# A hybrid decoder layer on eight cores: first weights asked for together, first gates inside the first step, and a sample's two matmul pairs put on groups of the array

## The chip, the cores and the metric

One Trainium2 chip, all eight cores. Each core runs the same program on its own data: one prompt sequence of 2048 positions (the batch of 8 is split over the cores) and 16 of the 128 sample rows. Cores don't talk to each other. The metric is device time in microseconds (us) of the slowest core.

## The reference, cut to what matters

One layer is computed for the prompt and, with the same weights, for one new token of each of 128 samples.

```python
xn = rms_norm(x);  z = xn @ w_in          # q | k | v | g | gu | gv | a_ret | a_gm
# retention, 4 heads, key dim 256, value dim 512, chunks of 128 positions
scores = einsum('bthd,bshd->bhts', qc, kc) * intra_decay
o = einsum('bhts,bshv->bthv', scores, vc) + einsum('bthd,bhdv->bthv', qc, state) * q_decay
new_state = chunk_decay * state + einsum('bthd,bthv->bhdv', kc * k_decay, vc)
branch_ret = (silu(g) * head_rms(o)) @ w_ret_o
...
m = sigmoid(a_ret) * branch_ret + sigmoid(a_gm) * branch_gm;  x = x + m @ w_o
x = x + SwiGLU(rms_norm(x));  y = rms_norm(x)
```

For a sample the retention is one position long: its state (256 x 512 per head, read from memory) is scaled by the head's gamma, the outer product of its k and v is added, the result is stored, and its output is q times that new state. Sixteen samples and four heads make 64 such states per core, 512 KB each.

## The kernel before, in words

The program is written by hand for the five engines, each with its own list of instructions and semaphores between them. It has stages: retention (to about 590 us), then the branch projections, the merge and the feed-forward part. The change touches the retention stage alone.

**The prologue.** SP asks for the 16 sample rows and the constants, the prompt's first three tiles of 128 rows, a norm gain and the rotary table (`cs_load(0)`). GpSimd (POOL) asks for the weights, 2 MB each in float32 and 1 MB as bf16 in SBUF: `load_q(0)` (q and k of head 0, two transfers into slot 0, semaphore `d_w[0]`), `load_v(0)` (slot 1) and `load_g(0)` (slot 2). POOL asks for q/k once the constants are there (`d_cst`), for v once q/k has landed, and for g once v has landed. SP holds back x tiles 4 to 8 (`x_load`) until q/k has landed. TensorE transposes the first four tiles of normed x (`xn_t`, L288) between groups of 30 idle matmuls (L406), computes q and k of the first 400 columns (`qk_pair`, L310, 16 matmuls each), v of chunk 0 (`v_proj(0)`, L317), the samples' v and their k transposed (`sample_v`, L317 and L341), transposes tiles 4 to 6 and computes the gate of chunk 0 (`g_proj(0)`, L317).

**The step.** Then 64 steps n follow, head h = n // 16 and chunk c = n % 16. One step on TensorE is, in this order: the scores (L447, 2 matmuls of 128 columns); the transposes of k (L456, 2); `v_proj(n+1)` (8 matmuls of 512 columns, L317); scores times v (L469); q times state (L474, 2); the state's increment (L480, 2); in 10 steps of most heads a `qk_pair` for the next block (16 matmuls, L310), which follows the pattern of `qk_slot`; `g_proj(n+1)` (8, L317); the output of sample n-1 (`sample_o`, L400, 2 matmuls with 16 output rows); the increment of sample n's state (L509, 2 matmuls with 16 contracted rows). Head 0's steps also transpose one more tile of x (L288), up to tile 16. I call a step **long** if it has a `qk_pair` and **short** if it has none.

**What ties the engines.** v and g of all chunks go through one PSUM bank (2): `v_proj` waits until ScalarE has taken the last gate out (`g_ev`, Silu, L741), `g_proj` until ScalarE has taken v out (`v_ev`, L734). The k transposes share bank 6 with the output, so L456 waits for `go_ok`, set by VectorE's L1109, which is behind ScalarE's square (L826) and POOL's two small operations (L1325, L1328). The sample's new state is VectorE's L1028 (bank 4 and 5, from L509; semaphore `sst`), and L480 of the same step writes banks 4 and 5 again, so it waits for `sst`. ScalarE scales the transposed k (L812, `kd_ok`), for which L469 waits. At c = 0 ScalarE takes the samples' v and k out (L802, L807). At c = 1 of heads 1 to 3 the last head's samples are finished: ScalarE squares their output in bank 3 (L752), POOL makes the factor, VectorE multiplies by the gate (`sample_gate`, L1037).

**The two sample pairs.** The lines to follow in the code are these:

```python
ins = eng.matmul(PS[0:NS, 3, :], qsel[:, hf, b, :], SDb[n % 2][:, hf, :],
                 start=(b == 0 and hf == 0), stop=(b == NCH - 1 and hf == 1))
...
ins = eng.matmul(PS[:, 4 + hf, :], ksel[n % 2][0:NS, hf * 128:(hf + 1) * 128], vbs[0:NS, :], start=True, stop=True)
```

In the first, hf = 0, 1 are the two halves of the key dimension, summed in one PSUM region of 16 partitions. In the second they are the two halves of the state, written into two banks from the same 16 rows.

## Time and profile before

| what | value |
|---|---|
| time, median of the runs | 1545.62 us |
| time of the profiled execution | 1542.79 us |
| its span (core 6, the slowest of 8: 1535.7 to 1541.2) | 1541.2 us |
| mean granted TensorE clock of the cores | 0.986 to 0.988 |
| TensorE busy | 1476.0 us (96%), 8110 matmuls |
| VectorE busy | 706.9 us (46%) |
| ScalarE busy | 522.7 us (34%) |
| POOL busy | 237.8 us (15%) |
| chain that ended last, by engine | PE 91%, DMA 4%, ACT 2%, issue 1%, DVE 1%, POOL 1% |
| moved by DMA | 163.07 MB, mean 106 GB/s |

The profile is one execution, shown for its slowest core. Matmuls overlap: one of 512 columns is recorded as about 380 ns long, but the next starts after about 215 ns, so a pair is recorded as 0.60 us. PE is TensorE's matmuls, PEld its weight loads, DVE VectorE, ACT ScalarE. The granted clock is in parts of full speed (2.4 GHz): 0.50 is its lower level, 1.2 GHz.

### The profile page before, as it was taken

The page shows a single profiled execution, that of the slowest core. Times are in us where ns is not written, and L with a number is a line of the kernel's source. Part 1 is how long each engine was busy: PE and PEld are TensorE (multiplying, and loading weights), DVE is VectorE, ACT ScalarE, POOL GpSimd, SP SyncE. Part 2 cuts the span into 40 slices and gives each one's busy share as a digit, 9 for nine tenths or more (in the row PEclk, how much of TensorE's full clock was granted, in tenths as well). Part 3 has the DMA queues.
Part 4 walks back from the last instruction along what each step waited for, and adds up shares of the span by engine and source line. Part 5 has one row for each costly group of instructions (what it writes and reads, how often), then busy time and mean ns, then how long its engine had stood idle before and what let it go on. Part 6 is the DMA issues. An engine that isn't in the chain of part 4 may idle for free.

```text
span 1541.2 us, 23650 instructions; the slowest of 8 cores (1535.7 to 1541.2 us)
## 1 busy us (share of the span) xinstructions
PE 1476.0 (96%) x8110; PEld 741.8 (48%) x8110; DVE 706.9 (46%) x850; ACT 522.7 (34%) x913; POOL 237.8 (15%) x442
## 2 busy tenths in 40 slices
PE   5499999999999999999999889999999999999997
PEld 4244444444444445555555445555554555455543
DVE  3177666666766662111156654465224222322246
ACT  2267455555455562111334511145110111011122
POOL 2133222222212221000133300011000000000011
PEclk9699999999999999999999999999999999999999
DMA  8589679969977888050310083154052331230013
GB/s 177 110 202 235 173 174 213 212 173 192 217 194 185 209 186 182 1 82 1 57 29 1 1 139 55 12 153 102 9 76 34 55 56 17 39 55 1 0 67 154
DMA packets 136853, 163.07 MB, mean 106 GB/s; under 512 B 39264, under 2 KB 94944, under 8 KB 136736
## 3 DMA queue, kind: packets, MB, share of 16 engines
q1 hardware_dynamic: 85248, 114.89, 26.7%
q0 software_dynamic: 51488, 46.66, 22.6%
q8 instruction: 68, 1.11, 0.3%
q14 instruction: 49, 0.40, 0.1%
HBM read 155.63 MB, written 44.17 MB: 130 GB/s over the span
## 4 chain that ended last, share of the span: by engine, by line
PE 91%; DMA 4%; ACT 2%; issue 1%; DVE 1%; POOL 1%; SPq 0%; POOLq 0%; ACTq 0%; DVEq 0%
PE PS L317 15%; PE PS L702 11%; PE PS L687 10%; PE PS L691 10%; PE PS L378 7%; PE PS L310 7%; PE PS L643 4%; PE PS L366 4%; PE PS L606 4%; PE PS L547 3%; PE PS L600 3%; DMA W<-w_in 3%; PE PS L561 3%; PE PS L400 2%; PE PS L509 2%; PE PS L480 2%
## 5 line engine op out<-in xcount | busy, mean ns | idle before, releaser
L317 PE MATMUL PS<-W,XT 128*128 128x512 bf16 (+1 forms) x1088 | 260.3, 383 | 25.2 <-DMA W<-w_in 24.7
L1250 DVE TENSOR_TENSOR MT<-PS,TM 128x384 bf16<-128x384 f32 (+2 forms) x110 | 64.7, 588 | 238.6 <-PE PS L691 235.1
L954 ACT ACTIVATE TM<-PS 128x384 f32<-128x384 f32 (+2 forms) x110 | 56.6, 515 | 346.2 <-PE PS L687 284.8
L687 PE MATMUL PS<-XT,W 128*128 128x384 bf16 (+2 forms) x880 | 171.5, 338 | 0.3 <-ACT XT L942 0.3
L691 PE MATMUL PS<-XT,W 128*128 128x384 bf16 (+2 forms) x880 | 171.5, 338 | 0.0
L317 PEld LDWEIGHTS PS<-W,XT 128*128 128x128 bf16 (+1 forms) x1088 | 102.1, 98 | 137.6 <-issue 35.8
L702 PE MATMUL PS<-W,MT 128*128 128x512 bf16 (+1 forms) x748 | 162.3, 379 | 0.0
L310 PE MATMUL PS<-XT,W 128*128 128x384 bf16 (+2 forms) x640 | 118.2, 338 | 3.4 <-DVE MT L1014 2.1
L691 PEld LDWEIGHTS PS<-XT,W 128*128 128x128 bf16 x880 | 86.1, 98 | 67.4
L687 PEld LDWEIGHTS PS<-XT,W 128*128 128x128 bf16 x880 | 85.9, 98 | 67.5 <-issue 0.7
L378 PE MATMUL PS<-GT,W 128*128 128x384 bf16 (+2 forms) x640 | 118.2, 338 | 0.0
L1325 POOL TENSOR_TENSOR stat<-stat,cstt 128x1 f32<-128x1 f32 (+1 forms) x119 | 23.8, 200 | 601.7 <-ACT TM L826 297.2
L702 PEld LDWEIGHTS PS<-W,MT 128*128 128x128 bf16 (+1 forms) x748 | 72.3, 97 | 89.7 <-issue 2.6
L1102 DVE SCALAR_TENSOR_TENSOR TM<-TM,PS 128x1024 f32<-128x1024 f32 x60 | 73.2, 1219 | 68.1 <-PE PS L480 68.1
L1259 DVE TENSOR_TENSOR GT<-PS,GT 128x1024 f32<-128x1024 f32 x48 | 58.8, 1225 | 75.6 <-PE PS L702 75.6
L310 PEld LDWEIGHTS PS<-XT,W 128*128 128x128 bf16 x640 | 62.5, 98 | 55.8 <-issue 3.9
L741 ACT ACTIVATE TM<-PS 128x512 bf16<-128x512 f32 x64 | 38.2, 597 | 146.0 <-PE PS L317 146.0
L1057 DVE TENSOR_TENSOR MT<-PS,TM 128x384 bf16<-128x384 f32 (+2 forms) x40 | 23.5, 588 | 136.9 <-PE PS L378 136.9
L378 PEld LDWEIGHTS PS<-GT,W 128*128 128x128 bf16 x640 | 62.6, 98 | 49.2
L1028 DVE SCALAR_TENSOR_TENSOR MT<-MT,PS 128x1024 f32<-128x1024 f32 x64 | 77.5, 1211 | 1.6 <-PE PS L509 1.4
L600 PE MATMUL PS<-XT,W 128*128 128x384 bf16 (+2 forms) x320 | 63.5, 342 | 7.4 <-DVE MT L1177 7.4
L1328 POOL TENSOR_TENSOR stat<-stat,mhalf 128x1 f32<-128x1 f32 (+1 forms) x119 | 66.4, 558 | 17.1 <-POOL stat L1325 0.2
(119 smaller groups left out, 1889.7 us busy)
## 6 DMA issues: line engine op xcount, KB each, us to landing
MT<-st_in SPq DMA_DIRECT2D x64, 512.0 KB, 5.6
rss<-MT SPq DMA_DIRECT2D x64, 512.0 KB, 3.9
W<-w_in POOLq DMA_DIRECT2D x16, 1024.0 KB, 13.2
W<-w_ffn_in POOLq DMA_DIRECT2D x10, 1024.0 KB, 14.4
GT<-xp SPq DMA_DIRECT2D x16, 512.0 KB, 9.6
TM<-xp SPq DMA_DIRECT2D x16, 512.0 KB, 3.6
...
```

The lines of the kernel that those rows point to most:

```text
L310: ins = eng.matmul(PS[:, u, 0:e - a], w[:, kc, kk * 256 + u * 128:kk * 256 + (u + 1) * 128], XT[:, kc, a:e], start=(kc == 0), stop=(kc == 7))
L317: ins = eng.matmul(PS[0:e - a, bank, :], XT[:, kc, a:e], w[:, kc, :], start=(kc == 0), stop=(kc == 7))
L366: ins = eng.matmul(PS[:, ba, 0:e - a], w[:, kc, fl * 128:(fl + 1) * 128], XT[:, kc, a:e], start=(kc == 0), stop=(kc == 7))
L378: ins = eng.matmul(PS[:, br, 0:e - a], w[:, kc, fl * 128:(fl + 1) * 128], GT[:, kh * 8 + kc, a:e], start=(kh == 0 and kc == 0), stop=(kh = ...
L600: ins = eng.matmul(PS[:, ba, 0:e - a], w[:, kc, fl * 128:(fl + 1) * 128], XT[:, kc, a:e], start=(kc == 0), stop=(kc == 7))
L687: ins = eng.matmul(PS[:, pr[0], 0:e - a], w[:, kc, (fl % 4) * 128:(fl % 4 + 1) * 128], XT[:, kc, a:e], start=(kc == 0), stop=(kc == 7))
L691: ins = eng.matmul(PS[:, pr[1], 0:e - a], w[:, kc, (fl % 4) * 128:(fl % 4 + 1) * 128], XT[:, kc, a:e], start=(kc == 0), stop=(kc == 7))
L702: ins = eng.matmul(PS[0:e - a, pr[j], :], MT[:, kc, a:e], w[:, kc, :], start=(kc == 0), stop=(kc == nk - 1))
L1028: STT(out=SD[n % 3], in0=SD[n % 3], scalar=GAM[n // NCH], in1=PS[:, 4:6, :], op0=ALU.mult, op1=ALU.add).then_inc(sst, 1)
L1102: STT(out=S, in0=S, scalar=CD[h], in1=PS[:, 4:6, :], op0=ALU.mult, op1=ALU.add).then_inc(s_up, 1)
L1250: TT(out=MT[:, un[2], a:e], in0=PS[:, pr[1], 0:e - a], in1=SL[gi % 3][:, 0:e - a], op=ALU.mult).then_inc(f_done, 1)
L1328: eng.tensor_tensor(out=st, in0=st, in1=mhalf[0:p, :], op=ALU.pow).then_inc(s_out, 1)
```

## The change

It has four parts.

1. POOL asks for q/k, v and g of head 0 one right after the other, ahead of every wait; it also clears a small buffer (`ksv`) first. SP holds x tiles 4 to 8 back until x tile 3 has landed, and no longer until q/k has.
2. The transposes of tiles 4 to 6 and `g_proj(0)` move from the prologue into step 0: the tiles behind the state's increment, the gate in front of `g_proj(1)`. The order in which v and g use bank 2 follows that (v 0, v 1, g 0, g 1), and ScalarE's and VectorE's lists move alike.
3. `sample_o` writes the first half's product to PSUM partitions 0 to 15 and the second's to 32 to 47, so to two column groups of the array. The sum of the halves becomes work of its own: ScalarE copies the upper rows to SBUF (`o_copy_s`), VectorE adds (`sample_sum`), and square and gate read the sum from SBUF. `sample_gate` moves behind VectorE's gating of chunk 1. This is once per head.
4. The increment's second matmul takes its rows from partitions 32 to 47, so another row group. ScalarE therefore makes two copies each of the samples' v and k (once per head), and POOL's selection per step (`ksel`) works on 48 rows of 128 and no longer on 16 rows of 256.

```diff
-    ksel = [view(TMf, 24064 + 512 * i, [256], BF16) for i in range(2)]
-    ksv = view(TMf, 25088, [256], BF16); qsel = view(TMf, 25600, [2, 16, 16], BF16)
+    ksel = [view(TMf, 24064 + 256 * i, [128], BF16) for i in range(2)]
+    ksv = view(TMf, 25088, [128], BF16); qsel = view(TMf, 25600, [2, 16, 16], BF16)
+    sos = view(TMf, 26624, [DV], F32)
...
             for hf in range(2):
-                ins = eng.matmul(PS[0:NS, 3, :], qsel[:, hf, b, :], SDb[n % 2][:, hf, :],
-                                 start=(b == 0 and hf == 0), stop=(b == NCH - 1 and hf == 1))
+                ins = eng.matmul(PS[32 * hf:32 * hf + NS, 3, :], qsel[:, hf, b, :], SDb[n % 2][:, hf, :],
+                                 start=(b == 0), stop=(b == NCH - 1), tile_position=(0, 32 * hf))
...
-        for i in range(4, XAHEAD):
-            if due(xt_ev, i - 1):
-                eng.wait_ge(xt_ev, i - 1)
-            xn_t(i, 6 + i % 2)
-        g_proj(0)
...
+            if n == 0:
+                if due(scm_ok, 1):
+                    eng.wait_ge(scm_ok, 1)
+                xn_t(4, 7)
+                xn_t(5, 3)
+                if due(xt_ev, 5):
+                    eng.wait_ge(xt_ev, 5)
+                xn_t(6, 7)
...
+            if n == 0:
+                g_proj(0)
             if n + 1 < N:
                 g_proj(n + 1)
...
             for hf in range(2):
-                ins = eng.matmul(PS[:, 4 + hf, :], ksel[n % 2][0:NS, hf * 128:(hf + 1) * 128], vbs[0:NS, :], start=True, stop=True)
+                r = 32 * hf
+                ins = eng.matmul(PS[:, 4 + hf, :], ksel[n % 2][r:r + NS, :], vbs[r:r + NS, :], start=True, stop=True, tile_position=(r, 0))
...
+        def o_copy_s(h):
+            if due(so_full, 16 * (h + 1)):
+                eng.wait_ge(so_full, 16 * (h + 1))
+            if due(gos_ok, h):
+                eng.wait_ge(gos_ok, h)
+            eng.copy(out=sos[0:NS, :], in_=PS[32:32 + NS, 3, :]).then_inc(so_hi, 1)
...
-                eng.copy(out=vbs[0:NS, :], in_=PS[0:NS, 0, :]).then_inc(vs_ev, 1)
+                eng.copy(out=vbs[0:NS, :], in_=PS[0:NS, 0, :])
+                eng.copy(out=vbs[32:32 + NS, :], in_=PS[0:NS, 0, :]).then_inc(vs_ev, 1)
...
+            TT(out=sos[0:NS, :], in0=PS[0:NS, 3, :], in1=sos[0:NS, :], op=ALU.add).then_inc(so_sum, 1)
...
-        if due(mh_ok, 1):
-            eng.wait_ge(mh_ok, 1)
+        load_q(0)
+        load_v(0)
+        load_g(0)
+        if due(mh_ok, 2):
+            eng.wait_ge(mh_ok, 2)
         if due(d_cst, 48):
             eng.wait_ge(d_cst, 48)
-        load_q(0)
-        for i in range(4):
+        for i in range(XAHEAD):
             rstd(i, trow(i), i % 4, eps0, x_sq, x_ve, x_rs)
-        if due(d_w[0], 32):
-            eng.wait_ge(d_w[0], 32)
-        load_v(0)
...
-        if due(d_w[1], 16):
-            eng.wait_ge(d_w[1], 16)
-        load_g(0)
...
-            eng.tensor_scalar(out=ksel[n % 2][0:NS, :], in0=ksv[0:NS, :], scalar1=eye[:, c:c + 1], scalar2=None, op0=ALU.mult).then_inc(ksel_ok, 1)
+            eng.tensor_scalar(out=ksel[n % 2][0:48, :], in0=ksv[0:48, :], scalar1=eye[:, c:c + 1], scalar2=None, op0=ALU.mult).then_inc(ksel_ok, 1)
...
         cs_load(0)
-        if due(d_w[0], 32):
-            eng.wait_ge(d_w[0], 32)
+        if due(d_x[3], 16):
+            eng.wait_ge(d_x[3], 16)
         for i in range(4, NXB):
             x_load(i)
```

The change moves instructions at three places of which the prediction speaks. The first is TensorE from the first v projection to the end of step 0, before (L310 is `qk_pair`, L317 with 128 rows v or g of a chunk and with 16 rows the samples' v, L341 their k transposed, L288 `xn_t`, L447 to L509 the step as above):

```order
L317 MATMUL PS<-W,XT 128x512 x8
L317 MATMUL PS<-W,XT 16x512 x8
L341 MATMUL PS<-identt,MT 16x128 x2
L288 MATMUL PS<-identt,GT 128x128 x24
L317 MATMUL PS<-W,XT 128x512 x8
L447 MATMUL PS<-MT 128x128 x2
L456 MATMUL PS<-identt,MT 128x128 x2
L317 MATMUL PS<-W,XT 128x512 x8
L469 MATMUL PS<-TM 128x512
L480 MATMUL PS<-TM 128x512 x2
L310 MATMUL PS<-XT,W 128x384 x16
L288 MATMUL PS<-identt,GT 128x128 x8
```

The same place after the change, with its line numbers (L319 is L317 before, L354 L341, L455 L447, L461 L456, L474 L469, L485 L480, L290 L288, L312 L310, L528 L509):

```order
L319 MATMUL PS<-W,XT 128x512 x8
L319 MATMUL PS<-W,XT 16x512 x8
L354 MATMUL PS<-identt,MT 16x128 x2
L455 MATMUL PS<-MT 128x128 x2
L461 MATMUL PS<-identt,MT 128x128 x2
L319 MATMUL PS<-W,XT 128x512 x8
L474 MATMUL PS<-TM 128x512
L485 MATMUL PS<-TM 128x512 x2
L290 MATMUL PS<-identt,GT 128x128 x24
L312 MATMUL PS<-XT,W 128x384 x16
L290 MATMUL PS<-identt,GT 128x128 x8
L319 MATMUL PS<-W,XT 128x512 x16
```

The 24 transposes now stand behind the first state increment, and the 8 matmuls that need the g weights moved from in front of the first scores to behind the first `qk_pair`, where they stand with the 8 of `g_proj(1)`.

The second place is POOL's queue in the prologue, before (L1304 is `load_w`, L1325 and L1328 the two operations of `rstd`):

```order
L1267 MEMSET mhalf 128x1
L1304 DMA W<-w_in 128x8x256 x2
L1325 TENSOR_TENSOR stat<-stat,cstt 16x1
L1328 TENSOR_TENSOR stat<-stat,mhalf 16x1
L1325 TENSOR_TENSOR stat<-stat,cstt 128x1
L1328 TENSOR_TENSOR stat<-stat,mhalf 128x1
L1325 TENSOR_TENSOR stat<-stat,cstt 128x1
L1328 TENSOR_TENSOR stat<-stat,mhalf 128x1
L1325 TENSOR_TENSOR stat<-stat,cstt 128x1
L1328 TENSOR_TENSOR stat<-stat,mhalf 128x1
L1304 DMA W<-w_in 128x8x512
```

and after the change (L1318 clears `ksv`, L1355 is `load_w`):

```order
L1317 MEMSET mhalf 128x1
L1318 MEMSET TM 48x128
L1355 DMA W<-w_in 128x8x256 x2
L1355 DMA W<-w_in 128x8x512 x2
L1376 TENSOR_TENSOR stat<-stat,cstt 16x1
L1379 TENSOR_TENSOR stat<-stat,mhalf 16x1
```

All four transfers of weights are now issued ahead of the first `rstd`.

The third place is VectorE at c = 1 of head 1 (of 2 and 3 alike), before (L1073 masks the scores, L1028 is the sample's state, L1084 `qsel`, L1037 `sample_gate`, L1102 the prompt's state, L1109 the gated output, L1013 to L1021 the rotary part):

```order
L1073 SCALAR_TENSOR_TENSOR TM<-PS,cstt 128x128
L1028 SCALAR_TENSOR_TENSOR MT<-MT,PS 128x1024
L1084 TENSOR_TENSOR TM<-MT,d16t 128x256 x2
L1037 SCALAR_TENSOR_TENSOR TM<-PS,stat,TM 16x512
L1102 SCALAR_TENSOR_TENSOR TM<-TM,PS 128x1024
L1109 SCALAR_TENSOR_TENSOR TM<-PS,stat,TM 128x512
L1013 TENSOR_TENSOR MT<-PS,TM 128x2x384
```

and after (L1117, L1067, L1133, L1149, L1156, L1052 are the same operations; L1072 is `sample_sum`, L1083 `sample_gate`):

```order
L1117 SCALAR_TENSOR_TENSOR TM<-PS,cstt 128x128
L1067 SCALAR_TENSOR_TENSOR MT<-MT,PS 128x1024
L1072 TENSOR_TENSOR TM<-PS,TM 16x512
L1133 TENSOR_TENSOR TM<-MT,d16t 128x256 x2
L1149 SCALAR_TENSOR_TENSOR TM<-TM,PS 128x1024
L1156 SCALAR_TENSOR_TENSOR TM<-PS,stat,TM 128x512
L1083 SCALAR_TENSOR_TENSOR TM<-TM,stat 16x512
L1052 TENSOR_TENSOR MT<-PS,TM 128x2x384
```

One operation on 16 rows is new in front of `qsel`, and the gate moved behind L1109 (now L1156).

## Rows read from the trace of the kernel before

**Rows 1.** Busy time of each engine in a stretch; clock, DMA share and GB/s last.
```profile
330.00:457.00 127.00, 127.00 (x647) 55.36 (x647) 86.29 (x107) 67.27 (x118) 31.18 (x54) 1.00 0.88 196
```

**Rows 2.** Timeline of the start: start, length (us), engine, line, what, [idle before].
```profile
25.05 2.87 PE L310 MATMUL PS<-XT,W 128*128 128x400 bf16 x16 [1.24 <-DMA W<-w_in]
...
30.07 2.87 PE L310 MATMUL PS<-XT,W 128*128 128x400 bf16 x16 [2.14 <-DVE MT L1014]
...
48.80 5.54 PE L317 MATMUL PS<-W,XT 128*128 128x512 bf16 x16 [15.86 <-DMA W<-w_in]
...
66.12 3.57 PE L317 MATMUL PS<-W,XT 128*128 128x512 bf16 x8 [8.80 <-DMA W<-w_in]
...
77.77 0.60 PE L509 MATMUL PS<-TM 16*128 16x512 bf16 x2
```

**Rows 3.** Busy time by stretch at the start, columns as in the first group.
```profile
2.00:24.00 22.00, 14.86 (x182) 14.31 (x182) 5.04 (x4) 9.02 (x13) 4.89 (x10) 1.00 0.91 173
26.00:51.00 25.00, 6.99 (x34) 3.22 (x32) 8.29 (x10) 2.30 (x4) 1.98 (x5) 0.69 0.97 247
```

**Rows 4.** DMA queues, 31 to 47 us: packets, MB, share of the 16 engines.
```profile
q1 hardware_dynamic: 1027, 2.82, 60.3%
q0 software_dynamic: 980, 1.00, 44.2%
```

**Rows 5.** Busy time while the first v projection runs, columns as in the first group.
```profile
48.00:52.40 4.40, 3.60 (x9) 1.12 (x10) 0.00 (x0) 0.00 (x0) 0.00 (x0) 0.50 0.53 208
```

**Rows 6.** ScalarE's operations by line and form, 66 to 120 us: busy us, mean ns.
```profile
L721 ACT ACTIVATE GT<-GT 128x1024 bf16<-128x1024 f32 x5 | 5.3, 1059 | 0.0
...
L727 ACT COPY XT<-PS 128x1024 bf16<-128x1024 bf16 x5 | 5.1, 1012 | 7.9 <-PE PS L288 7.9
L826 ACT ACTIVATE TM<-PS 128x512 bf16<-128x512 f32 x6 | 3.6, 598 | 2.2 <-PE PS L474 2.2
```

**Rows 7.** Timeline, end of a long step of head 1.
```profile
263.25 0.60 PE L400 MATMUL PS<-MT,TM 128*16 128x512 bf16 x2
263.47 0.60 ACT L741 ACTIVATE TM<-PS 128x512 bf16<-128x512 f32 x1 [3.14 <-PE PS L317]
...
263.78 0.60 PE L509 MATMUL PS<-TM 16*128 16x512 bf16 x2
...
264.32 0.28 PE L447 MATMUL PS<-MT 128*128 128x128 bf16 x2
...
264.55 1.89 PE L317 MATMUL PS<-W,XT 128*128 128x512 bf16 x8
```

**Rows 8.** Timeline, end of step 0 (no L400 in this step).
```profile
77.94 0.60 ACT L741 ACTIVATE TM<-PS 128x512 bf16<-128x512 f32 x1 [0.72 <-PE PS L317]
...
78.68 1.89 PE L317 MATMUL PS<-W,XT 128*128 128x512 bf16 x8
```

**Rows 9.** Timeline, end of a short step of head 1.
```profile
254.77 0.75 DVE L1109 SCALAR_TENSOR_TENSOR TM<-PS,stat,TM 128x512 bf16<-128x512 f32 x1 [0.22 <-POOL stat L1328]
...
255.91 0.28 PE L456 MATMUL PS<-identt,MT 128*128 128x128 bf16 x2
...
256.03 1.89 PE L317 MATMUL PS<-W,XT 128*128 128x512 bf16 x8
```

**Rows 10.** Timeline, between steps 1 and 2 of head 0.
```profile
89.61 0.46 ACT L812 ACTIVATE TM<-PS,cstt 128x256 bf16<-128x256 bf16 x1
...
90.22 0.38 PE L469 MATMUL PS<-TM 128*128 128x512 bf16 x1
```

**Rows 11.** Timeline, steps 1 and 2 of head 2.
```profile
346.08 0.74 DVE L1037 SCALAR_TENSOR_TENSOR TM<-PS,stat,TM 16x512 bf16<-16x512 f32 x1 [0.79 <-POOL stat L1328]
...
348.93 0.96 DVE L1013 TENSOR_TENSOR MT<-PS,TM 128x768 f32<-128x768 f32 x1 [0.29 <-PE PS L310]
...
352.21 1.21 DVE L1028 SCALAR_TENSOR_TENSOR MT<-MT,PS 128x1024 f32<-128x1024 f32 x1
...
354.08 0.59 PE L480 MATMUL PS<-TM 128*128 128x512 bf16 x2
```

92 lines of the change are left out of this document (63 added, 29 removed).

## The prediction

> **What bounds the kernel now.** I read the page's shares first, then the busy time of a stretch of retention, then the start as a timeline, then the last microsecond of single steps. From 330 to 457 us TensorE is busy for 127.00 of 127.00 us at full clock, VectorE for 86, ScalarE for 67, and the DMA engines for 0.88 of it [rows 1]. There a matmul less is time less, as long as nothing else is nearly late. The start is another thing. The second q/k matmul group of 16 ends at 32.94 us, TensorE then waits 15.86 us for the v weights and, after some work, 8.80 us for the g weights, and the increment of step 0 (L509) starts at 77.77 [rows 2]. So the change can gain at two places: the start, which transfers bound, and the end of each step, which TensorE bounds.
>
> **The start.** Asking earlier adds no bandwidth, so I count the work of the DMA engines. It is 0.91 of 22 us up to 24 us, and 0.97 of 25 us from 26 to 51 us: 20.0 + 24.3 = 44.3 us of all 16 engines, in which q/k, v, x tiles 0 to 9, the constants, two rotary tables and two states came [rows 3]. The second table and the second state (0.92 MB) will be asked for after the q/k matmuls, as before. The hardware queue took 0.603 x 16 = 9.6 us for 2.82 MB [rows 4], so these two are 3.1 us. What is left is 41.2 us without a pause from about 2 us on: **v lands at 43**, not 48.7. This comes from the same total, whoever goes first.
>
> Who goes first decides when q/k lands. In 31 to 47 us, while both queues had work, the hardware queue (x tiles) moved 1027 packets and the software queue (weights) 980: packet for packet, though one moved 2.82 MB and the other 1.00 [rows 4]. q/k is made of 2048 packets of 512 B, and ahead of it or beside it now stand x tiles 1 to 9, which before came after it. I take it that q/k ends just when that queue runs dry, with v behind it alone. v costs 0.442 x 16 / 1.00 = 7.1 us per MB [rows 4], 7.4 us, so **q/k lands at 35.6**, 10.6 us later than now. DMA: Bandwidth & Descriptors in the Trainium skill (section on queues, rings and completion order) says that each DMA engine takes turns between its queues by packet; by that rule small packets lose against large ones, and the trace agrees (1027 against 980). If q/k went first instead, its matmuls would be done long before v, and `v_proj(0)` would start at 43: 2 us more.
>
> TensorE's work from there: 7.9 us from the start of the first q/k group to the end of the second [rows 2], plus a re-warm. After the wait before v the clock was at 0.50, its 1.2 GHz level, and 8 matmuls took 3.6 us where they take 1.9 at full clock [rows 5, 7], so 1.7. TensorE now stands still from about 24 to 35.6, so I put that 1.7 on the q/k groups: `v_proj(0)` starts at 35.7 + 9.6 = 45.3, with v there since 43. Then at full clock: v 1.9, samples' v 1.7, transposes and scores 0.6, v of chunk 1 1.9, ScalarE's cast 0.6; it is 52.0. Now ScalarE's list bounds: the square of x tile 7 (1.06 + 0.19), the square of the output (0.6 + 0.2), three copies of x tiles of 1.0 each [rows 6], 5.1 us, it is 57.1. The q/k group of block 1 takes 2.8, the next transposes 0.6, gate 0 1.9, its Silu 0.9 with hand-over, gate 1 1.8: 65.1, and L509's successor starts at about 65.5. The g weights land 7.4 + 3.1 us after v, at 53.5, and are wanted at 60.5: hidden. **Gain at the start: 77.8 - 65.5 = 12.3, taken as 12.** Bounds: 4, if v lands 3 us later and the sparse stretch from 52 to 57 costs the clock twice; 18, if q/k lands near 30 and its groups hide fully behind v.
>
> **The two pairs.** In a pair the second matmul starts 0.22 after the first (0.60 for two of 0.38). From L400 to L509 it is 0.53, from L509 to L447 0.54 [rows 7]: 0.43 for the two, and 0.10 for the change of form. The change keeps these three changes of form and lets the second matmul of each pair start with the first, if the array does that. It then frees 0.21 twice, 0.43 a step. No row shows two tiles at once, so the price of the second matmul lies between nothing and 0.31 (its own 0.21 and another 0.10). I take nothing, since the two write different partitions or banks and load their weights into different parts of the array. TensorEngine Tiling in the Trainium skill (key properties) speaks against any change of mode, which drains TensorE, and for two tiles of one mode, which run in parallel; the first agrees with the 0.10, the second no row here shows. By that page the gain below stands; if each second tile drained too, the slower rival would.
>
> But the step doesn't get 0.43. Behind the pairs come scores, transposes and `v_proj`, which waits for the Silu of the gate just computed. In a long step the Silu ends at 264.07 and `v_proj` starts at 264.55 [rows 7]. Where `v_proj` did wait, it started 0.14 after the Silu's end (78.54 to 78.68) [rows 8]. So it can start at 264.21: **0.34 at most**. In a short step L456 waits for VectorE's gated output, which ends at 255.52; its own hand-over and two transposes put `v_proj` at 255.77 and not 256.03 [rows 9]: **0.26**. As both are less than 0.43, half an overlap would bring nearly the same.
>
> In head 0, ScalarE squares another x tile between Silu and the scaled k (L812). That ends at 90.07 and L469 starts at 90.22, just behind it [rows 10]. There the wait for L812 takes what the pairs give, in the nine gaps into steps 1 to 9: 0. Of the other 54, 16 follow a short step without extra matmuls (0.26, so 4.2) and 38 don't (0.34, so 12.9): 17.1.
>
> **What is added.** Once per head VectorE adds the halves, a 16-row operation like L1037 (0.74). Chunk 1 of heads 1 to 3 is VectorE's fullest step: it idles 0.79 and 0.29 of 8.5 us [rows 11]. The new sum takes the place of the first idle, but the gate moves behind L1109, whose releaser (ScalarE's square) is later too, as two sample operations stand ahead of it on ScalarE. I put the rotary part 0.7 later, and so the next step's L1028, which ends at 353.42 now. L480, due at 354.08 - 0.34 = 353.74, waits for it: 0.5 with hand-over, three times. At chunk 0 ScalarE makes two more small copies ahead of L812: between 0 and 0.6 on the path, taken as 0.3, three times. Together **-2.4**. POOL's selection has half the columns; it is asked for a step ahead, so it counts nothing. At the end, ScalarE's Sigmoid of unit 2 waits for the last samples' gate, some 4 us, beside 24 matmuls of unit 2 (5 us): nothing, and 4 us at worst.
>
> **The sum.** 12 + 17.1 - 2.4 = 26.7. The profiled execution took 1542.8, so 1516.1. The runs' median is 2.8 higher, and I predict against it: 1545.6 - 26.7 = **1519**.
>
> **The rivals.**
> - More on both sides. If the bank 2 loop doesn't bind, the pairs give 63 x 0.43 = 27; with 16 at the start and -2.4 that is 1505. For it: the start has room in the order of queues. Against: Silu's 0.60 and its 0.14 are seen. Chance 0.20.
> - The start gives nothing. q/k, 10 us later, meets a half clock more than once, and ScalarE's chain in step 0 eats the rest. 17.1 - 2.4 = 14.7 is left: 1531. For it: everything in front of `v_proj(0)` now comes later than before. Chance 0.14.
> - The change doesn't do what it says: the pairs run one after the other. Then only 12 - 2.4 is left: 1536. For it: no row shows two tiles at once. Chance 0.06.
> - Slower: the second tile costs another change of form, 0.10 more per pair, so 0.2 x 63 = 12.6, with 4 at the start and -2.4: 1557. It decides from where a pair takes over 0.31 between its first matmul and the next line's. Chance 0.04.
> - DMA as the bound: at 0.88 busy now, 3% shorter steps ask for 0.91 [rows 1]; no wait of TensorE for it is seen in retention. A few us at most; it is within the range of the forecast.
>
> **How the numbers follow.** The forecast holds 0.56, with its own range of 1511 to 1526. What a measurement of this kernel can tell from no change is about 2%, 31 us: below 1515 is faster, above 1576 slower. The first rival is faster, and a part of the forecast's low side (0.06): 0.26. Nothing but a part of the slower rival, or an unforeseen wait, reaches 1576: 0.02. The rest, 0.72, is within 2%. The range leaves out the lower half of the first rival and the two last ones: 1505 to 1534.
>
> **What would show it.** In the changed profile: the first q/k group at 35 to 36 and `v_proj(0)` at 45; L528 of step 0 at 65.5; packets of both queues equal in number while both have work; pairs recorded as two matmuls with the same start; in head 1, Silu's end to `v_proj` 0.14 in long steps, and idle time of TensorE there that ends with ScalarE; L485 waiting for L1067 in chunk 2 of heads 1 to 3. The forecast is wrong if q/k lands before 30 or v after 47, if a pair's second matmul starts 0.2 behind the first, or if `v_proj` in long steps starts before 0.14 after Silu's end.

## The result, and the profile after

The changed kernel takes 1523.1 us (median of 4 runs, 1520.96 to 1523.88) where the kernel before takes 1545.6. The ratio is **0.9861, 95% interval 0.9847 to 0.9875**: 1.4% faster. A ratio of 1 lies outside the interval, but the gain is below the 2% that is asked for here before a kernel is called faster. Forecast were 1519 and a gain of 26.7; the gain is 21.5 by the ratio and 22.5 by the medians. The profiled execution took 1523.88 against 1542.8 before, and the slowest core's span went from 1541.2 to 1522.3, 18.9 less. One plain remark for the runs below: comparisons use undisturbed runs only, so a median that a disturbed run pulled up does not count, but the ratio does.

The first and the last increment (L509 before, L528 now) cut the execution in three.

| slowest core, us | before (core 6) | after (core 2) | gain | forecast |
|---|---|---|---|---|
| increment of step 0 starts | 77.77 | 67.16 | 10.6 | 12 |
| from there to the increment of step 63 | 502.95 | 494.31 | 8.6 | 14.7 |
| behind it | 960.49 | 960.87 | -0.4 | 0 |

The slowest core is not the same one. Over all eight, step 0's increment starts at 71.8 to 78.0 before (mean 75.5) and at 60.1 to 67.2 after (mean 63.6): 12.0 in the mean. The middle stretch is 492.5 to 492.7 on cores 0, 3 and 7, and 494.2 to 494.3 on the other five.

The start, timeline of TensorE on core 2: start, length, engine, line, what, [idle before], as in [rows 2].

```profile
8.66 3.36 PE L419 MATMUL PS<-identt 128*128 128x128 bf16 x30 [8.66 <-DMA d16t<-d]
19.00 0.35 PE L290 MATMUL PS<-identt,GT 16*128 16x16 bf16 x8 [6.97 <-DVE GT L1036]
...
30.36 2.87 PE L312 MATMUL PS<-XT,W 128*128 128x400 bf16 x16
35.37 2.87 PE L312 MATMUL PS<-XT,W 128*128 128x400 bf16 x16 [2.14 <-DVE MT L1053]
46.01 5.72 PE L319 MATMUL PS<-W,XT 128*128 128x512 bf16 x15 [7.77 <-DMA W<-w_in]
```

The first q/k group (L312) starts at 30.36 without a wait for its weights. What comes in front of it is late instead: the warm-up group waits 8.66 us for a constant, and the first transposes (L290) wait for VectorE's normalization (L1036), which waits for the gain vector and x tile 1. The first squares of x tile 1 (ScalarE) and the first normalization, and behind them SP's issue of x tiles 4 to 8:

```profile
14.33 1.06 ACT L740 ACTIVATE GT<-GT 128x1024 bf16<-128x1024 f32 x1 [8.68 <-DMA GT<-xp]
...
17.58 2.47 DVE L1036 SCALAR_TENSOR_TENSOR GT<-GT,stat 16x1024 bf16<-16x1024 f32 x2 [17.58 <-DMA GT<-g_mix]
...
21.29 4.83 SPq L1494 DMA_DIRECT2D GT<-xp  x5
```

The DMA queues from 2 to 22 us (packets, MB, share of 16 engines; answers to [rows 4], earlier stretch), and the second of the two q/k transfers, issued at 2.67 (KB, us from issue to landing):

```profile
q1 hardware_dynamic: 1295, 2.73, 55.2%
q0 software_dynamic: 2002, 1.04, 47.5%
...
W<-w_in POOLq DMA_DIRECT2D x1, 512.0 KB, 25.7
```

By 22 us the weights' queue has moved 2002 packets, most of them q/k's. Its last packets come later: q/k has landed whole at 28.4, 2 us before TensorE wants it (24.6 to 28.4 over the cores, where the first q/k group starts at 27.1 to 30.4). The small transfers came later than before: on the slowest cores the constant landed at 8.5 (before 5.8), x tile 1 at 14.2 (8.5) and the gain vector at 17.5 (10.7). x tiles 4 to 8 are asked for at 21.29, when most of q/k is through. The chain of waits says the same of the v weights: `3.54 41.95 DMA W<-w_in`, from 3.54 to 45.5.

The end of a long step of head 1 in the changed kernel, TensorE and ScalarE's Silu (the same place as [rows 7]):

```profile
230.14 0.39 PE L413 MATMUL PS<-MT,TM 128*16 128x512 bf16 x2
...
230.36 0.60 ACT L760 ACTIVATE TM<-PS 128x512 bf16<-128x512 f32 x1 [3.14 <-PE PS L319]
...
230.46 0.39 PE L528 MATMUL PS<-TM 16*128 16x512 bf16 x2
230.78 0.28 PE L455 MATMUL PS<-MT 128*128 128x128 bf16 x2
230.90 0.28 PE L461 MATMUL PS<-identt,MT 128*128 128x128 bf16 x2
231.10 1.24 PE L319 MATMUL PS<-W,XT 128*128 128x512 bf16 x5
```

A pair is recorded as 0.39 for two matmuls, the time of one, where it was 0.60: both start together. From L413 to L528 it is 0.32, from there to L455 0.32 (before: 0.53 and 0.54). And the value projection (L319) starts at 231.10, 0.14 after the end of the Silu (230.96), as the forecast had it.

Where the stretch lost is seen in a few single places. At the rotation of head 0 in step 12, core 2, TensorE and VectorE:

```profile
163.93 0.39 PE L528 MATMUL PS<-TM 16*128 16x512 bf16 x2
166.03 0.27 PE L455 MATMUL PS<-MT 128*128 128x128 bf16 x2 [1.71 <-DVE MT L1060]
...
166.56 3.10 PE L319 MATMUL PS<-W,XT 128*128 128x512 bf16 x7
```

Eight such matmuls take 1.89 elsewhere; here seven take 3.10. Busy times from 166 to 170 us, core 0 and then core 2 (columns as in [rows 1], the granted clock third from the end):

```profile
166.00:170.00 4.00, 4.00 (x25) 1.83 (x24) 3.24 (x6) 0.85 (x2) 0.61 (x2) 1.00 0.50 157
```

```profile
166.00:170.00 4.00, 3.90 (x13) 1.64 (x15) 1.48 (x2) 0.71 (x2) 0.00 (x0) 0.58 0.87 219
```

Core 0 waits the same 1.71 us for L1060 and keeps 1.00; core 2 goes on at 0.58, mostly its 1.2 GHz level. That is the 1.7 us by which five cores' stretch is longer than the three others'. Before, the wait at this place was 1.29 and no core's clock fell.

At chunk 10 of head 1, VectorE and then TensorE, core 2:

```profile
285.61 0.69 DVE L1059 TENSOR_TENSOR MT<-MT 128x512 bf16<-128x512 f32 x1
286.22 0.68 DVE L1060 TENSOR_TENSOR MT<-MT 128x512 bf16<-128x512 f32 x1
286.82 0.35 DVE L1117 SCALAR_TENSOR_TENSOR TM<-PS,cstt 128x128 bf16<-128x128 f32 x1
287.08 1.21 DVE L1067 SCALAR_TENSOR_TENSOR MT<-MT,PS 128x1024 f32<-128x1024 f32 x1
...
287.42 0.38 PE L474 MATMUL PS<-TM 128*128 128x512 bf16 x1
287.63 0.59 PE L479 MATMUL PS<-TM,MT 128*128 128x512 bf16 x2
288.44 0.59 PE L485 MATMUL PS<-TM 128*128 128x512 bf16 x2 [0.21 <-DVE MT L1067]
```

The rotation of the 512-column block holds VectorE until 286.9. The mask (L1117) and the samples' state update (L1067) follow with no idle time between, and TensorE waits for the latter at L485. What the pairs give is waited away here.

From chunk 1 to 2 of head 2, VectorE and then TensorE, core 2:

```profile
339.12 0.55 DVE L1060 TENSOR_TENSOR MT<-MT 128x384 bf16<-128x384 f32 x1
339.58 0.34 DVE L1117 SCALAR_TENSOR_TENSOR TM<-PS,cstt 128x128 bf16<-128x128 f32 x1
...
340.18 0.38 PE L474 MATMUL PS<-TM 128*128 128x512 bf16 x1 [0.21 <-DVE TM L1117]
...
341.20 0.59 PE L485 MATMUL PS<-TM 128*128 128x512 bf16 x2 [0.21 <-DVE MT L1067]
```

Here the gate stands in front of the rotation, and TensorE waits twice for VectorE.

Below, a "gap" is the time from one step's increment to the next's, compared with before. It reads the same on every core where no clock falls: 0.34 shorter in most steps, 0.23 in seven, 0.00 up to step 9 of head 0 but for the first (0.21), 0.00 behind steps 10 and 11 of head 0 and at chunks 9 and 10 of heads 1 to 3, 0.04 once in head 3, 0.13 after chunk 14, **0.15 longer** into the next head's chunk 0, and **0.41 longer** from chunk 1 to chunk 2.

### The profile page after: what moved, and what is told of

Same layout as the page of the kernel before. It is cut to its first block, busy times and chain, and to the rows that moved or that the text cites. A ratio compares the mean times of both kernels' runs of the same rounds, so it can differ in the third digit from the quotient of the medians.

```text
span 1522.3 us, 23558 instructions; the slowest of 8 cores (1515.3 to 1522.3 us)
## 1 busy us (share of the span) xinstructions
PE 1448.8 (95%) x7987; PEld 739.7 (49%) x8110; DVE 706.7 (46%) x854; ACT 528.8 (35%) x925; POOL 219.1 (14%) x443
## 3 DMA queue, kind: packets, MB, share of 16 engines
q0 software_dynamic: 51488, 46.66, 21.5%
## 4 chain that ended last, share of the span: by engine, by line
PE 85%; DVE 4%; issue 3%; ACT 3%; DMA 3%; POOL 1%; DVEq 0%; ACTq 0%; POOLq 0%; another core or an unknown queue 0%
PE PS L319 12%; PE PS L721 11%; PE PS L710 10%; PE PS L706 10%; PE PS L391 7%; PE PS L312 6%; PE PS L662 4%; PE PS L379 4%; PE PS L625 4%; PE PS L566 3%; PE PS L619 3%; PE PS L580 3%; DMA W<-w_in 3%; PE PS L485 2%; PE PS L479 1%
## 5 line engine op out<-in xcount | busy, mean ns | idle before, releaser
L319 PE MATMUL PS<-W,XT 128*128 128x512 bf16 (+1 forms) x1048 | 253.8, 383 | 11.6 <-DMA W<-w_in 7.8
L710 PE MATMUL PS<-XT,W 128*128 128x384 bf16 (+2 forms) x880 | 171.5, 338 | 0.0
L706 PE MATMUL PS<-XT,W 128*128 128x384 bf16 (+2 forms) x858 | 166.8, 337 | 1.8 <-ACT XT L981 0.6
L319 PEld LDWEIGHTS PS<-W,XT 128*128 128x128 bf16 (+1 forms) x1088 | 100.4, 97 | 125.5 <-issue 20.1
L312 PE MATMUL PS<-XT,W 128*128 128x384 bf16 (+2 forms) x639 | 118.1, 338 | 3.5 <-DVE MT L1053 2.1
L1149 DVE SCALAR_TENSOR_TENSOR TM<-TM,PS 128x1024 f32<-128x1024 f32 x60 | 73.2, 1221 | 68.6 <-PE PS L485 65.9
L312 PEld LDWEIGHTS PS<-XT,W 128*128 128x128 bf16 x640 | 62.4, 98 | 55.6 <-issue 3.9
L1067 DVE SCALAR_TENSOR_TENSOR MT<-MT,PS 128x1024 f32<-128x1024 f32 x64 | 77.5, 1212 | 1.0 <-PE PS L528 1.0
L619 PE MATMUL PS<-XT,W 128*128 128x384 bf16 (+2 forms) x312 | 61.7, 341 | 7.7 <-DVE MT L1227 7.3
```

Of the source, the lines that this page charges most:

```text
L312: ins = eng.matmul(PS[:, u, 0:e - a], w[:, kc, kk * 256 + u * 128:kk * 256 + (u + 1) * 128], XT[:, kc, a:e], start=(kc == 0), stop=(kc == 7))
L319: ins = eng.matmul(PS[0:e - a, bank, :], XT[:, kc, a:e], w[:, kc, :], start=(kc == 0), stop=(kc == 7))
L619: ins = eng.matmul(PS[:, ba, 0:e - a], w[:, kc, fl * 128:(fl + 1) * 128], XT[:, kc, a:e], start=(kc == 0), stop=(kc == 7))
L706: ins = eng.matmul(PS[:, pr[0], 0:e - a], w[:, kc, (fl % 4) * 128:(fl % 4 + 1) * 128], XT[:, kc, a:e], start=(kc == 0), stop=(kc == 7))
L710: ins = eng.matmul(PS[:, pr[1], 0:e - a], w[:, kc, (fl % 4) * 128:(fl % 4 + 1) * 128], XT[:, kc, a:e], start=(kc == 0), stop=(kc == 7))
L1067: STT(out=SD[n % 3], in0=SD[n % 3], scalar=GAM[n // NCH], in1=PS[:, 4:6, :], op0=ALU.mult, op1=ALU.add).then_inc(sst, 1)
```

## The experiments

**1. Start or steps.** Two kernels hold one half of the change each: of the diff above `p_start` has the lines on POOL's and SP's loads, the x tiles, `v_proj` and `g_proj`, `p_pairs` all the others (`eye`, `ksel`, `ksv`, `sos`, the two `tile_position`, copies, sum, gate).

> The kernel before with the start of the changed one alone (weights asked for at once, the new order of step 0); the sample matmuls are the old ones. Theory (start and pairs are independent): the increment of step 0 starts where it does in the changed kernel, between 60 and 67 us by core, 12 us earlier than before in the mean of the cores; from there to the increment of step 63 it takes as long as before, 502.9 us on every core (gap from step 11 to 12: 10.07, TensorE's wait for VectorE's rotation 1.3, full clock). Time 1545.6 - 11 = 1534 to 1535. Rival (part of what retention failed to gain is the work of step 0 that now lies inside it, or the x tiles that come in another order): the stretch from step 0 to step 63 gets longer than 502.9 by some 2 to 5 us, and the time is 1537 to 1540.

> The kernel before with the two tile pairs alone (sample output in two column groups, increment in two row groups, and the copies and the sum that they need); the start is the old one. Theory: from the increment of step 0 to that of step 63 it is 8.7 to 10.3 us shorter than 502.9, with the gaps of the changed kernel: 0.34 less in long steps, 0.23 in short ones, 0.00 in head 0 up to step 9 and after chunks 9 and 10 of heads 1 to 3, and 0.4 longer from chunk 1 to 2. TensorE's wait for the rotation in step 12 grows from 1.3 to 1.7 us, and on those cores where the clock falls at it the gap is 1.7 longer. Time 1536. With p_start the two gains add up to the 22 of the whole change. Rival (the two parts lean on each other): the stretch gains 12 or more without the new start, or under 6, and the sum of the two is off by over 3 us.

`p_start`: 0.9925 (0.991 to 0.9941), which is 11.6 us of 1544.4. Step 0's increment starts at 58.4 to 66.5 (mean 61.9), and the stretch is 502.9 on six cores. On two it is 504.6: there the clock fell at the same wait, which is 1.29 in this kernel, as before the change (core 3):

```profile
161.99 0.60 PE L525 MATMUL PS<-TM 16*128 16x512 bf16 x2
163.88 0.27 PE L453 MATMUL PS<-MT 128*128 128x128 bf16 x2 [1.29 <-DVE MT L1040]
...
173.75 0.60 PE L525 MATMUL PS<-TM 16*128 16x512 bf16 x2
```

So the fall does not need the pairs' longer wait, and my expectation of 502.9 on every core missed on these two. `p_pairs`: 0.9941 (0.9926 to 0.9956), 9.1 us; stretch 492.6 on five cores, 494.3 to 494.4 on three, with gap for gap the numbers of the changed kernel. 11.6 + 9.1 = 20.7, against 21.5 for the whole (0.0139 x 1545.6). Each of these gains is uncertain by some 2.3 us, so it is the stretches that show the two halves to be independent: 502.9 without the pairs, and 492.6 with them under either start.

**2. One pair alone.** `p_row` makes only the increment in two row groups, `p_col` only the output in two column groups.

```diff
 p_row:
-                ins = eng.matmul(PS[:, 4 + hf, :], ksel[n % 2][0:NS, hf * 128:(hf + 1) * 128], vbs[0:NS, :], start=True, stop=True)
+                r = 32 * hf
+                ins = eng.matmul(PS[:, 4 + hf, :], ksel[n % 2][r:r + NS, :], vbs[r:r + NS, :], start=True, stop=True, tile_position=(r, 0))
```

> The kernel before with the increment alone in two row groups (two copies of k and v of the samples on two sets of partitions, halves of 128 columns); output and start are the old ones. Cap theory (the step can give only 0.34 in long steps and 0.23 in short ones, since the value projection waits for the Silu, or the transposes for VectorE's gated output): one pair frees 0.21 and gets nearly all of it, 0.21 in long steps and 0.21 in short ones, and nothing is added at chunk 1. The stretch from step 0 to step 63 gains 8 to 9 us, nearly as much as both pairs, time 1537. Rival (no cap; the second pair of the two brings as much as the first): 0.17 in long steps, half of the 0.34, and the stretch gains 4.5 to 5, time 1541.

> The kernel before with the samples' output alone in two column groups (with ScalarE's copy of the upper half, VectorE's sum and the gate's new place at chunk 1); increment and start are the old ones. Cap theory: 0.21 in long steps and 0.21 in short ones, and the gap from chunk 1 to 2 of heads 1 to 3 is longer by 0.4 to 0.5, as in the changed kernel, since that comes from the sum and the gate; the gap from chunk 15 to the next head gains 0.2, since no copies are added there. The stretch gains about 8 us, time 1537 to 1538. Rival (chunk 1 to 2 is longer because the pairs as such end earlier and leave VectorE behind): that gap is longer by 0.1 or less here.

Ratios 0.9950 (0.9933 to 0.9967) and 0.9961 (0.9945 to 0.9976). One pair shortens long steps by 0.21 and short ones by 0.21; both together by 0.34 and 0.23. The second pair therefore brings 0.13 and 0.02. In rows, the increments of steps 22 and 23 in `p_row` (core 4) and in the changed kernel (core 2; before: 8.52 apart):

```profile
261.85 0.39 PE L512 MATMUL PS<-TM 16*128 16x512 bf16 x2
...
270.16 0.39 PE L512 MATMUL PS<-TM 16*128 16x512 bf16 x2
```

```profile
252.52 0.39 PE L528 MATMUL PS<-TM 16*128 16x512 bf16 x2
...
260.70 0.39 PE L528 MATMUL PS<-TM 16*128 16x512 bf16 x2
```

That is 8.31 and 8.18. `p_row`'s stretch is 495.3 on six cores and 495.5 on two, 7.6 shorter. `p_col`'s is 494.9 to 495.0 on four, 8.0 shorter, and 496.6 to 497.0 on the four others, where the clock fell. Both pairs together give 10.3. The two kernels also price the additions apart. Into a new head's chunk 0, `p_row` is 0.36 longer and `p_col` 0.21 shorter, so ScalarE's two extra copies cost 0.36 + 0.21 = 0.57. From chunk 1 to 2, `p_row` is 0.21 shorter and `p_col` 0.27 to 0.41 longer, so copy, sum and gate cost some 0.5 to 0.6. At chunks 9 and 10 each gives 0.00 alone: the stop there needs neither pair.

**3. The bound of the long step.** `t_cap` is the changed kernel with the output pair ahead of the gate projection.

```diff
+            if n > 0:
+                sample_o(n - 1)
             if n + 1 < N:
                 g_proj(n + 1)
             else:
                 a_unit(0, 1)
-            if n > 0:
-                sample_o(n - 1)
```

> The changed kernel with the samples' output pair of each step ahead of the gate projection instead of behind it; the same instructions, one place moved. Cap theory (in long steps the value projection starts 0.14 after the end of the Silu of that gate, so only what stands between gate and value projection is hidden by the Silu): with 0.32 less of work behind the gate, TensorE stands still for it. Long steps lose all that the pairs gave, the gap gains 0.02 to 0.05 where it gained 0.34; short steps lose likewise, to 0.05 or less. The stretch from step 0 to 63 is 502 to 503 without a fall of the clock, not 492.6: time 1532 to 1534. Rival (no cap: the 0.34 was what the pairs as such free): moving a pair changes nothing, the gaps stay at 0.34 and 0.23 and the time at 1523.

1.0143 (1.0124 to 1.0163): slower than both kernels, and far slower than my expectation. The stretch is 538.2 to 538.3 on seven cores, 536.6 on the one whose clock did not fall, where I had expected 502 to 503. Long steps are as the bound asks: they are 0.42 longer than in the changed kernel, 0.32 that the Silu no longer covers and 0.10 for one more change of form (three before, four now). The value projection waits for the Silu:

```profile
262.27 0.39 PE L528 MATMUL PS<-TM 16*128 16x512 bf16 x2
263.24 1.89 PE L319 MATMUL PS<-W,XT 128*128 128x512 bf16 x8 [0.24 <-ACT TM L760]
```

Short steps were to lose what they had gained, and came out 1.5 to 1.7 longer than before the change. What I missed are 17 steps where the pair now waits for ScalarE's cast of the state (L790), up to 1.5 us each. The waits of TensorE on the slowest core (line, releaser: us in total, times, longest):

```profile
PE PS L413 <- ACT MT L790: 23.9, 17, 1.5
PE PS L319 <- ACT TM L760: 15.9, 62, 0.8
```

That cast stands behind the output's square on ScalarE. In a step without a q/k group the pair now comes before it is done, and the gate projection had covered it.

**4. The start.** Three kernels change who comes first. `s_cst`: POOL waits for the constants, then asks for q/k, v and g back to back. `s_latex`: SP asks for x tiles 4 to 8 when v has landed. `s_both` does both.

```diff
 s_cst:
-        load_q(0)
-        load_v(0)
-        load_g(0)
         if due(mh_ok, 2):
             eng.wait_ge(mh_ok, 2)
         if due(d_cst, 48):
             eng.wait_ge(d_cst, 48)
+        load_q(0)
+        load_v(0)
+        load_g(0)
 s_latex:
-        if due(d_x[3], 16):
-            eng.wait_ge(d_x[3], 16)
+        if due(d_w[1], 16):
+            eng.wait_ge(d_w[1], 16)
         for i in range(4, NXB):
```

> The changed kernel, but POOL waits for the three constants before it asks for q/k, v and g (all three still one behind the other, without a wait between them). Theory (the weights' packets, on their way from 3.5 us, are what makes the constants, x tile 1 and the gain vector late, and with them the chain of x tiles): the warm group starts near 6 again and not at 9 to 11, the first q/k group at 25 to 27 and not at 27 to 30, if q/k has landed by then, and TensorE then only waits longer for v, which comes no earlier than before, at 43 to 46, since the DMA engines' work is the same and starts later. So step 0's increment stays where it is, 63 to 65 in the mean of the cores: 1523 to 1525, no gain. Rival (the chain of x tiles sets the start): everything is 3 to 5 us earlier, 1519.

> The changed kernel, but SP asks for x tiles 4 to 8 only when v has landed (before: when x tile 3 has). Theory (v is late because some 2.6 MB of x tiles, about 9 us of all DMA engines, shares the queues with it): v lands at 34 to 37 and not at 40 to 46, the v projection of chunk 0 follows the second q/k group without a wait, at 37 to 38, at full clock, and step 0's increment starts at 57 to 59 on every core instead of 60 to 67. Gain 5 to 7: 1516 to 1518. Rival (what follows v_proj(0) needs x tiles 4 to 6 and g, and they now come later): TensorE waits at the transposes of x tile 4 instead, the increment of step 0 stays at 63 or later, 1523 to 1526.

> The changed kernel with both: the constants ahead of the weights, x tiles 4 to 8 behind v. Theory: the first q/k group goes with the chain of x tiles (25 to 27) or with q/k's landing, whichever is later, v lands at 34 to 37 as in the run with late x tiles alone, so now TensorE waits some 2 to 4 us for v, and step 0's increment is at 55 to 58: 1515 to 1518, at most 2 earlier than with late x tiles alone. Rival (v is asked for later and so lands later): equal to or up to 2 us slower than late x tiles alone.

`s_cst`: 0.9882 (0.9864 to 0.9899), mean of step 0's increment 68.8 where the changed kernel has 63.6 and I had expected 63 to 65. The chain of x tiles is early again (the warm group starts at 5.5 to 6.2), so the weights' packets were what had made it late. But q/k is not there:

```profile
39.00 5.34 PE L312 MATMUL PS<-XT,W 128*128 128x400 bf16 x16 [14.93 <-DMA W<-w_in]
46.48 4.55 PE L312 MATMUL PS<-XT,W 128*128 128x400 bf16 x16 [2.14 <-DVE MT L1053]
...
70.56 0.39 PE L528 MATMUL PS<-TM 16*128 16x512 bf16 x2
```

q/k lands at 36.1 to 39.3 on the eight cores. That is what I had forecast for the change itself (35.6), and it needs a start of the weights' queue behind the x tiles. Behind that wait both groups run at a lower clock (granted 0.52 and 0.62; 5.34 and 4.55 instead of 2.87). `s_latex`: 0.9837 (0.9822 to 0.9853), mean 60.8, where I had expected 57 to 59 on every core. TensorE no longer waits for v: the first v projection starts at 36.0 to 39.1 by core, where it started at 40.0 to 46.0, 4.6 earlier in the mean. Of that, 2.8 reach step 0's increment. On two cores v of chunk 1 waits 3.8 and 3.1 us for ScalarE's cast of chunk 0, which stood behind the squares of x tiles that now come late (0.9 or less on the others):

```profile
46.89 1.89 PE L319 MATMUL PS<-W,XT 128*128 128x512 bf16 x8 [3.05 <-ACT TM L753]
...
64.93 0.39 PE L528 MATMUL PS<-TM 16*128 16x512 bf16 x2
```

On six cores another part goes to the clock: the next q/k group (L312, 384 columns), behind the waits for x tiles, takes 4.2 to 5.3 us and not 2.8. In the changed kernel that is so on three cores (4.4), and before on none.

`s_both`: 0.9837 (0.9819 to 0.9855), mean 63.4, where I had expected 55 to 58: constants first makes q/k wanted before it is there again (waits of 3.3 to 6.3 on all eight cores). Next I took the cast out of that queue.

```diff
 s_order (with s_latex):
-        x_square(4)
-        x_square(5)
         v_evac(0)
-        x_square(6)
+        x_square(4)
+        x_square(5)
```

> The run with late x tiles (tiles 4 to 8 asked for behind v), and ScalarE makes the cast of v of chunk 0 ahead of the squares of x tiles 4 and 5, and the square of tile 6 behind the cast of chunk 1. Theory (with late x tiles TensorE waited 0.9 to 3.8 us at the v projection of chunk 1, since ScalarE's cast of chunk 0 stood behind squares that waited for x tiles 4 and 5): that wait is gone, and step 0's increment starts at 57.5 to 60 by core, against 58.3 to 64.9 (mean 60.8) with late x tiles alone; time 1517 to 1518. Rival (the three x tiles are what step 0 waits for, wherever the cast stands): the wait moves to the transposes of x tiles 4 to 6, mean 60.5 and 1520 as before.

0.9829 (0.9815 to 0.9843), mean 61.3: the rival. The wait at chunk 1 is gone, and TensorE waits 0.8 to 2.3 at L474 and 2.1 to 2.7 at the transposes instead (in the changed kernel 0.3 and 1.8). The q/k group behind them now takes 4.1 to 5.3 on all eight cores. Core 1, from 54.2 to 59.1 us:

```profile
54.20:59.10 4.90, 4.90 (x18) 2.35 (x19) 0.55 (x1) 0.00 (x0) 0.43 (x1) 0.54 0.00 0
```

The x tiles are what is late, and the stretch around them, where TensorE works with pauses, costs the clock. How far such means can be trusted: with one and the same start they are 61.9 (`p_start`), 63.6, 64.2 (`t_cap`) and 64.4 (`r_fix`), and with the old start 75.5 to 78.1 in four kernels. So late x tiles gain 1 to 3 us, and 60.8 and 61.3 are not to be told apart.

**5. Retention, and all of it.** `r_fix` makes three edits in the changed kernel: (a) the value projection of chunk 13 ahead of the scores in step 12; (b) at chunks 9 and 10 of heads 1 to 3, the rotation's last two operations behind the next step's mask and state update; (c) the samples' gate in chunk 2.

```diff
 (a)
+            if n == 12:
+                v_proj(n + 1)
             if due(rot_ok, 2 * m + 2):
                 eng.wait_ge(rot_ok, 2 * m + 2)
 (b)
             if n > 0:
                 sample_state(n - 1)
+            if n > 0 and late(n - 1):
+                rotary(5 * h + CB[c - 1] + 1, qk_slot(n - 1), 1)
...
-                rotary(m + 1, qk_slot(n))
+                rotary(m + 1, qk_slot(n), 0 if late(n) else 2)
 (c)
-            if c == 1 and h > 0:
+            if c == 2 and h > 0:
                 sample_gate(h - 1)
```

> The changed kernel with three edits in retention, each of which shows in gaps of its own. (a) In step 12 of head 0 the v projection of chunk 13 goes ahead of the scores, which wait for the rotation: theory, the wait of 1.7 us is filled, the clock stays up on every core, and the gap from step 11 to 12 is 9.0 to 9.5 where it is 10.0 or 11.8. (b) At chunks 9 and 10 of heads 1 to 3 VectorE makes the last two operations of the rotation only behind the next step's mask and state update: theory (VectorE's order, not its sum of work, takes what the pairs give there), the two gaps that gained 0.00 gain 0.3 each, six in all; rival (VectorE's sum of work bounds), they stay at 0.00 to 0.1. (c) The samples' gate is made in chunk 2 instead of chunk 1, their transposes in chunk 3: theory (the gate and the sum together overfill VectorE in chunk 1), the gap from chunk 1 to 2 goes from 0.41 longer to 0.2 or more shorter; rival (the sum alone, behind ScalarE's copy and the last output, does it), it stays 0.3 longer or more. Sum by the theory: 1.7 + 0.8 + 1.8 + 2 = 6 on cores whose clock fell, 1517 to 1519.

0.9833 (0.9811 to 0.9856); the stretch is 488.6 to 488.8 on seven cores. (a) The gap is 0.34 shorter than before on all eight, and no clock falls there. (b) Both gaps go from 0.00 to 0.47; the one behind them gives back 0.11. TensorE and VectorE at the place shown above:

```profile
284.02 0.35 DVE L1130 SCALAR_TENSOR_TENSOR TM<-PS,cstt 128x128 bf16<-128x128 f32 x1 [0.23 <-PE PS L460]
284.28 1.21 DVE L1080 SCALAR_TENSOR_TENSOR MT<-MT,PS 128x1024 f32<-128x1024 f32 x1
285.41 0.69 DVE L1062 TENSOR_TENSOR MT<-MT 128x512 bf16<-128x512 f32 x1
...
286.24 0.59 PE L492 MATMUL PS<-TM 128*128 128x512 bf16 x2
```

L492 (L485 before the edit) now follows without a wait. So VectorE's order was the bound, not its work. (c) The gap goes from 0.41 longer to 0.43 shorter, but some 0.3 of it is the gate's transposes, which moved with it to the next gap (0.34 to 0.00); and the Silu of the samples' gate at its new place costs 0.46 once in head 0. On core 5 one gap is 0.82 longer than before; there VectorE's gated output had waited 2.07 us for the DMA that empties its buffer, and the state update behind it 0.19 for the state's DMA.

`best` has the start of `s_order`, (a) to (c) with that Silu at its old place in head 0, and ScalarE's four small copies behind the scaled k.

```diff
 best (s_copies holds the four copies):
-            if c == 0:
+            if c == 0 and h == 0:
                 s_copies(n)
...
             eng.activation(out=kdt[n % 2], in_=bfbank(6)[:, 0:256], func=AF.Copy, scale=cst[:, 132 + h:133 + h]).then_inc(kd_ok, 1)
+            if c == 0 and h > 0:
+                s_copies(n)
```

> The start of the run before this one (late x tiles, ScalarE's new order) with the three edits of the retention run, where the Silu of head 0's sample gate is back at its old place, and a fourth: at chunk 0 of heads 1 to 3 ScalarE makes the scaled k first and its four small copies for the samples behind it. Theory (the two added copies stood ahead of the scaled k, for which TensorE waits): the gap from chunk 15 to the next head gains 0.2 to 0.34 where it lost 0.15; head 0's gap from step 2 to 3 is 0.00 again, not -0.46; the stretch from step 0 to 63 is 486.5 to 487.5. With step 0's increment at 59 and 961 behind the stretch: 1507 to 1509, 2.4% faster than before. Rival (gains of the steps are given back to DMA transfers, as one core showed at a state load): single gaps longer by 0.5 to 1.5 on several cores, and 1510 to 1514.

**0.9801 (0.9787 to 0.9815)**, 1514.8 us: 0.6% below the changed kernel, but 6 us or more above the 1507 to 1509 expected. The stretch is 487.0 to 487.2 on all cores, as expected. The gap into a new head gains 0.26, so those copies were what stood in front of k. But I had put step 0's increment at 59, and it is at 58.0 to 65.1 (mean 61.3), with the same stretch at a lower clock as in `s_order`: the q/k group at 384 columns takes 4.0 to 5.0 on all eight cores. The slowest core is the one whose chain of x tiles ends last (its first q/k group starts at 32.05, the others' at 27.7 to 31.4):

```profile
48.56 0.38 PE L481 MATMUL PS<-TM 128*128 128x512 bf16 x1 [2.36 <-ACT TM L848]
52.96 1.01 PE L293 MATMUL PS<-identt,GT 128*128 128x128 bf16 x8 [2.19 <-ACT XT L753]
55.22 5.00 PE L315 MATMUL PS<-XT,W 128*128 128x384 bf16 x16 [1.25 <-ACT XT L753]
```

## Why the prediction was right or wrong

**The start, 12 forecast, 10.6 (slowest cores) or 12.0 (mean).** The size holds, two of its steps do not, and that the size holds is in part luck. "q/k lands at 35.6" is wrong: it landed at 28.4 on core 2. I had put x tiles 1 to 9 ahead of it or beside it. But the weights were on their way from 3.5 us, tiles 2 and 3 were slowed by them, and tiles 4 to 8, which wait for tile 3, were asked for at 21.3. What bounded the first q/k group is the thing I did not look for: the constants, x tile 1 (ScalarE's square at 14.33, before at 8.63) and the gain vector, 5 us late. The group came at 30.4, 5 us before the forecast, and by my own sign (q/k before 30) the forecast is wrong here. The first v projection still came at 46.0, near the forecast's 45.3, but for another reason: TensorE then waited 7.8 for v on core 2 (2.7 to 7.8 over the cores), where v was to have been there first. Two errors met. "v lands at 43", from the total of DMA work, is right within its use: 40 to 46 by core, 45.5 on core 2, so order made little difference to it. The clock's price stood at another place than forecast on core 2, on the first v projection (5.72 for 15 matmuls) and not on the q/k groups; on cores 3, 6 and 7 the second q/k group paid too (4.4 to 4.6 for 2.9).

**The rule on DMA queues.** Where both queues had work throughout (31 to 45 us, core 2) they moved 868 and 990 packets:

```profile
q1 hardware_dynamic: 868, 2.60, 57.1%
q0 software_dynamic: 990, 1.00, 48.2%
```

DMA: Bandwidth & Descriptors in the Trainium skill (section on queues, rings and completion order) has each DMA engine take turns between its queues by packet. The trace agrees there to within 14%. From 2 to 22 us it was 1295 to 2002. I had used the rule for a stretch in which the hardware queue had, by its bytes, only three x tiles and the constants to move.

**The pairs.** That the second matmul of a pair starts with the first is right: 0.39 for two. The 0.10 per change of form stays, three times a step (0.32 = 0.21 + 0.10), and `t_cap` paid it once more for a fourth. TensorEngine Tiling in the Trainium skill (key properties) has tiles of one mode run in parallel, and the trace agrees. The cap is right too: 0.34 in long steps to the hundredth, 0.14 from Silu to value projection, and `p_row`, `p_col` and `t_cap` show that it is a bound and not a coincidence. Behind short steps 0.23 came for 0.26 in seven gaps; the others gave 0.34, 0.13 or 0.04. The nine gaps of head 0 gave 0.21 once and then 0.

**The step that failed: of the other 54 gaps 38 at 0.34 and 16 at 0.26, "17.1", less 2.4 for what is added.** Forecast were 14.7. What came is 10.3 where no clock fell. The missing 4.4 are, by gaps:
- Chunks 9 and 10 of heads 1 to 3 gave nothing: 6 x 0.34 = 2.0. I had read one long step, with 384 columns, and taken it for all. With 512, VectorE's rotation stands in front of mask and state update. `r_fix` (b) shows it.
- Copy, sum and gate at chunk 1: 0.41 longer where the forecast had 0.34 - 0.5 = -0.16; three times 0.25, 0.75.
- The copies at chunk 0: 0.57 (`p_row` against `p_col`), taken as 0.3; the gap is 0.15 longer and not 0.04 shorter: 0.6.
- After chunk 14, 0.13: with 0.26 forecast, 0.4 in three. `p_row` and `p_col` give 0.13 there as well, so something else bounds it; its cause I did not test.
- Steps 10 and 11 of head 0: nothing for 0.34 each, 0.7, against the unforeseen 0.21 of its first gap. In the first, TensorE waits 0.21 for L1067 as at chunk 10 of head 1; in the second it waits for the rotation, so a pair only lengthens the wait.
- One gap in head 3 gave 0.04, at least 0.2 less than forecast, its cause not tested. The rest is small change.

**Not forecast at all: the clock, 1.7 us.** On five of eight cores, the slowest among them, the wait in step 12 was followed by some 3 us at the low clock. It is not the change's doing alone (`p_start` has it on two cores at a wait of 1.29), but a gain on TensorE lengthens such a wait (1.29 to 1.71), and the wait was in the trace of before. Whether a longer one makes a fall likelier is not shown. `r_fix` (a) and `best` fill it, and there no core's clock falls.

The rival "more on both sides" had the cap wrong; "start gives nothing" and the two on the pairs are excluded by the rows above. DMA as the bound showed up only in single gaps of single cores: 0.82 and 0.25 on one core of `r_fix`, and 0.36 to 0.46 on one core each of `p_col`, `s_cst` and `s_both`.
